# Eight conditioning sums moved from the second output projection to the small projections of a two-layer hybrid step

## The chip, the cores and the metric

The kernel runs on one core of a Trainium2 chip, as one program. The core has five engines with instruction streams of their own: TensorE (PE in the profile, PEld for its weight loads), VectorE (DVE), ScalarE (ACT), GpSimd (POOL) and SyncE (SP). They meet at semaphores. Sixteen DMA engines move data between HBM and the on-chip memory (SBUF); transfers are requested by SP, ACT and POOL. The metric is the device time of one execution in microseconds (us).

## The reference

One inference step through two layers for 128 context tokens and 256 latent tokens, all in float32, model width 1024. Layer 0 mixes tokens by a bidirectional mLSTM, layer 1 by a bidirectional Mamba-2 scan; a mixture of 16 experts follows each. What the change touches is the conditioning: each layer takes six vectors of 1024 (shift, scale and gate of the mixer and of the experts), for context and latent tokens apart, from one large product.

```python
for i in range(DEPTH):                      # 2 layers
    mp = (silu(c_ctx) @ ada_w[i] + ada_b[i]).reshape(6, D_MODEL)
    ms = (silu(c) @ ada_w[i] + ada_b[i]).reshape(-1, 6, 1, D_MODEL)
    hp = xp * (1.0 + mp[1]) + mp[0]
    hs = xs * (1.0 + ms[:, 1]) + ms[:, 0]
    yp, ys = mixer(hp), mixer(hs)           # mLSTM (i = 0) or Mamba-2 (i = 1)
    xp = layer_norm(ALPHA * xp + mp[2] * yp)
    xs = layer_norm(ALPHA * xs + ms[:, 2] * ys)
    ...                                     # experts, with mp[3..5], ms[3..5]
```

In the mLSTM layer q, k and v come from small block-diagonal projections (blocks of 4 by 4), and the gates from `concatenate([q, k, v]) @ w_gates`.

## The kernel before

The kernel holds everything in one `program`, with one function for each engine, and each engine runs its list in order. Most of SBUF is one tile, `arena`, cut into regions that are used again and again, so most rows of the profile read `arena<-arena`.

**The conditioning product** has 96 columns of 128 outputs (48 for each layer, `mod[:, l, j, v]`, v is 0 for context and 1 for latent). The first 16 are made on TensorE at the start. Each of the other 80 is a *sum* on VectorE: POOL requests a transposed weight block (`ada_wT[l, j]`, 128x1024, 512 KB) into one of four slots, and VectorE multiplies it by the conditioning row of each kind and adds up along the row, in two passes. `summed(place, n)` on VectorE does the next n sums, `columns(place)` on POOL requests their blocks, and `c_silu(place)` on ACT applies the Silu to the conditioning rows, which are loaded afresh in each *place*, since the space is lent. `COLUMNS` says how many sums each place has: 12 beside the first projection, 36 around the first output projection, 8 between the layers and 24 in the second output projection. POOL requests block i when sum i - 4 is done (the semaphore `summed`), and VectorE waits for it to land:

```python
for v in range(2):
    ins = ve.scalar_tensor_tensor(out=products, in0=c_slots[place][i % 4], scalar=1.0, in1=rows[:, v, :],
                                  op0=ALU.mult, op1=ALU.mult, accum_out=mod[:, l, j, v:v + 1])
```

`biased` then adds the bias to a finished range of columns.

**The small projections** of layer 0 go over 16 column blocks c (`for c in range(KE)`). On TensorE: the q, k and v matmuls of block c (L939, L943), then `gates(c - 1)`, which is three gate matmuls of the block before (L923) and three transposes of its v (L929). `gates(c)` waits for the copies of q, k and v of block c out of the matmul banks. ACT copies q and v (L1631, L1635), VectorE copies k (L2029) and the transposed v (L2031), in the order k of block c, v of block c. POOL builds the block-diagonal weights of block c by three multiplies (L1450), once the v matmul of block c - 2 is done. Six banks are used in turn.

**The second output projection** (`project_back("yB", ...)`) multiplies the gated result of layer 1 by 16 slabs of `b_w_out` (L648), which SP requests into a ring of six as slabs are used up; between them SP requests the first expert weights of layer 1 (1 MB each), once the gated result is complete. After the sixth step TensorE makes four rows of the gate vector (`gate_rows`, L672); each waits for a diagonal that VectorE makes from finished columns (`diagonals`, L2207), and the third and fourth diagonal wait until the first and second row are done, since there are two places for them. VectorE's order is: two diagonals, 12 sums, two diagonals, 2 sums, the mean square, 10 sums, bias, and then the mixing and normalizing of the result (`mixed`).

## Time and profile before

| | before |
|---|---|
| time, median of 3 runs (lowest to highest) | 1317.05 us (1315.32 to 1317.55) |
| the profiled execution: its own time | 1316.8 us |
| the profiled execution: span of the trace | 1314.5 us |
| PE busy | 1213.3 us (92%), 5148 instructions |
| DVE busy | 716.8 us (55%), 1537 instructions |
| ACT busy | 375.2 us (29%) |
| POOL busy | 216.1 us (16%) |
| chain that ended last, by engine | PE 65%, DVE 12%, DMA 9%, issue 8%, ACT 4% |

The page lists busy time of each engine over the span; the chain that ended last follows the program back from its end, at each step to what released it. The mean granted clock of TensorE in this execution was 0.951 of full speed. A busy share over the whole span mixes stages, so stages are read apart: the small projections lie at about 120 to 174 us of the trace, the second output projection at about 1026 to 1130 us.

### The profile page before, as it was taken

Reading aid. Unit: us, or ns where it says so; the run is one execution under the profiler, and the core shown is the slowest. Engines: PE = TensorE matmul, PEld = TensorE weight load, DVE = VectorE, ACT = ScalarE, POOL = GpSimd, SP = SyncE. Lnnn points to the kernel's source line nnn. Section 1 sums busy time; section 2 is a strip of 40 time slices with the busy share of each in tenths; the row PEclk is TensorE's granted clock in tenths of the full one; section 3 lists DMA queues with packets and bytes.
Section 4 is the critical chain, followed back from the end, with each engine's and each line's share of the span. In section 5 each row is a group of like instructions: output and inputs, shape, how many; then the busy total and the mean of one; then the engine's idle time right before and its main releaser. Section 6 shows DMA issues by size and latency. Waiting matters only on the chain.

```text
span 1314.5 us, 14623 instructions
## 1 busy us (share of the span) xinstructions
PE 1213.3 (92%) x5148; PEld 657.2 (50%) x5148; DVE 716.8 (55%) x1537; ACT 375.2 (29%) x813; POOL 216.1 (16%) x310
## 2 busy tenths in 40 slices
PE   6999989999999799899968899989999999899973
PEld 3555554664556344743324465656666543654321
DVE  0497355333385499541116895457886688452124
ACT  1444332122300000311115353444546310311121
POOL 5121300000010010000413301003333110010401
PEclk9999999889999899799998899999999999799997
DMA  9752003237597386299966532234434699199974
GB/s 380 248 202 80 1 1 117 76 123 213 223 380 238 119 349 243 78 408 425 426 262 258 205 131 66 96 112 156 137 121 150 231 360 407 48 370 419 424 290 144
DMA packets 76452, 286.49 MB, mean 218 GB/s; under 512 B 7660, under 2 KB 19180, under 8 KB 62684
## 3 DMA queue, kind: packets, MB, share of 16 engines
q1 hardware_dynamic: 42128, 185.35, 36.9%
q0 software_dynamic: 16784, 62.54, 13.0%
q10 hardware_dynamic: 17468, 37.67, 7.9%
q8 instruction: 41, 0.67, 0.2%
q14 instruction: 31, 0.25, 0.1%
HBM read 257.11 MB, written 28.43 MB: 217 GB/s over the span
## 4 chain that ended last, share of the span: by engine, by line
PE 65%; DVE 12%; DMA 9%; issue 8%; ACT 4%; SPq 1%; POOL 0%; ACTq 0%; POOLq 0%; DVEq 0%
PE bank L628 21%; PE bank L793 7%; PE bank L648 5%; PE bank L1009 4%; DMA ring<-in_moe_gu 4%; DVE arena L1993 4%; PE bank L1196 3%; PE bank L813 3%; PE bank L1045 2%; DVE arena L2566 2%; PE bank L897 2%; PE bank L939 2%; DMA ring<-in_b_w_out 1%; PE bank L1037 1%; PE bank L1229 1%
## 5 line engine op out<-in xcount | busy, mean ns | idle before, releaser
L628 PE MATMUL bank<-hT,ring 128*128 128x384 f32 x896 | 301.7, 498 | 7.4 <-ACT arena L1611 4.2
L628 PEld LDWEIGHTS bank<-hT,ring 128*128 128x128 f32 x896 | 173.2, 195 | 128.3 <-issue 10.1
L648 PE MATMUL bank<-ring,arena 128*128 128x512 f32 (+1 forms) x512 | 174.6, 606 | 9.0 <-DVE arena L2181 7.2
L1993 DVE SCALAR_TENSOR_TENSOR arena<-arena 128x1024 f32<-128x1024 f32 x112 | 148.3, 1324 | 19.5 <-DMA arena<-in_ada_wT 12.1
L2017 DVE SCALAR_TENSOR_TENSOR arena<-arena,par 128x388 f32<-128x388 f32 x160 | 99.5, 624 | 60.4 <-ACT arena L1611 55.5
L648 PEld LDWEIGHTS bank<-ring,arena 128*128 128x128 f32 (+1 forms) x512 | 72.6, 195 | 101.2 <-issue 86.0
L793 PE MATMUL bank<-arena,hT 128*64 128x512 f32 (+2 forms) x384 | 102.9, 614 | 4.8 <-issue 4.8
L1196 PE MATMUL bank<-hT,ring 128*128 128x384 f32 x256 | 97.6, 507 | 0.8 <-ACT arena L1611 0.8
L1538 POOL TENSOR_TENSOR arena<-arena 128x192 f32<-128x192 f32 x64 | 43.3, 707 | 209.0 <-PE bank L1229 154.2
L1443 POOL DMA_DIRECT2D arena<-in_ada_wT x74 | 39.1, 531 | 234.0 <-DVE arena L1993 227.4
L793 PEld LDWEIGHTS bank<-arena,hT 128*64 128x64 f32 (+2 forms) x384 | 33.2, 141 | 62.1 <-issue 62.0
L2638 DVE TENSOR_TENSOR arena<-arena 128x1024 f32<-128x1024 f32 x32 | 41.7, 1304 | 35.6 <-ACT arena L1883 35.6
L813 PE MATMUL bank<-arena 128*64 128x512 f32 (+2 forms) x272 | 58.3, 597 | 2.7 <-ACT arena L1741 2.7
L2389 DVE TENSOR_TENSOR arena<-arena,bank 128x256 f32<-128x256 f32 x16 | 6.7, 421 | 94.7 <-ACT arena L1737 94.7
L1009 PE MATMUL bank<-ring,arena 128*128 128x512 f32 x128 | 58.2, 614 | 0.0
L1196 PEld LDWEIGHTS bank<-hT,ring 128*128 128x128 f32 x256 | 44.7, 192 | 26.4 <-issue 8.7
L2566 DVE TENSOR_SCALAR arena<-arena 128x128 f32<-128x128 f32 x192 | 49.9, 328 | 4.0 <-PE bank L1229 4.0
L1993 DVE SCALAR_TENSOR_TENSOR arena<-arena,hT 128x1024 f32<-128x1024 f32 x36 | 44.1, 1224 | 4.1 <-DMA arena<-in_ada_wT 3.1
L1879 ACT ACTIVATE arena<-arena 128x768 f32<-128x768 f32 x32 | 27.0, 843 | 66.2 <-DVE arena L2566 66.2
L1485 POOL DMA_INDIRECT arena<-htok,tok_at x16 | 15.2, 950 | 164.9 <-PE bank L779 126.4
L1009 PEld LDWEIGHTS bank<-ring,arena 128*128 128x128 f32 x128 | 25.1, 198 | 31.3 <-issue 31.2
L897 PE MATMUL bank<-arena,hT 128*128 128x512 f32 x48 | 25.5, 696 | 15.2 <-DMA arena<-yg,slots 15.2
(420 smaller groups left out, 1659.5 us busy)
## 6 DMA issues: line engine op xcount, KB each, us to landing
arena<-in_moe_gu SPq DMA_DIRECT2D x50, 1024.0 KB, 13.7
arena<-in_ada_wT POOLq DMA_DIRECT2D x74, 512.0 KB, 6.4
arena<-in_moe_dn SPq DMA_DIRECT2D x28, 1024.0 KB, 14.9
ring<-in_b_w_in SPq DMA_DIRECT2D x40, 512.0 KB, 3.5
ring<-in_a_w_in SPq DMA_DIRECT2D x32, 512.0 KB, 6.9
ring<-in_moe_gu SPq DMA_DIRECT2D x14, 1024.0 KB, 16.0
arena<-acs_rows ACTq DMA_DIRECT2D x32, 384.0 KB, 3.5
yg<-arena ACTq DMA_DIRECT2D x18, 512.0 KB, 8.0
```

The source lines that it names most:

```text
L628: last = mm(keys[j][1][:, 0:T], w[:, k, P * j:P * j + P], hT[:, 4 * half + k, :], start=half == 0 and k == 0, stop=half == 1 and k == 3, s ...
L648: last = mm(keys[t][1][p:p + tokens.shape[1], :], tokens, w[:, j, :], start=k == 0, stop=k == KE - 1, skip_group_check=True)
L793: last = mm(ps[c:c + n, :], m_hg[:, q % 2, P * k + c:P * k + c + n], v3(held, 4)[:, j, :], start=k == 0, stop=k == KD - 1)
L813: last = mm(ps[c:c + n, :], m_aT[:, P * f + c:P * f + c + n], v3(held, 2)[:, f, 512 * h:512 * h + 512], start=f == 0, stop=f == 1)
L897: last = mm(ps[:, :], w_diag[:, t, i, :], m_y[:, i, t, 512 * half:512 * half + 512], start=i == 0, stop=i == 1)
L1009: last = mm(keys[t - 1][1][:, :], a_qT[:, KH * h + 2 * half + j, P * t:P * t + P], w[:, j, :], start=half == 0 and j == 0, stop=half == 1 ...
L1196: last = mm(ps[:, 0:T], v3(w, 4)[:, k % 4, P * (c % 2):P * (c % 2) + P], hT[:, k, :], start=k == 0, stop=k == KD - 1, skip_group_check=True)
L1538: ins = pl.tensor_tensor(out=b_xdt[c % 2][:, d, :, PH * h:PH * h + PH], in0=b_x[:, :, P * c + PH * h:P * c + PH * h + PH], in1=b_col[:, o: ...
L1993: ins = ve.scalar_tensor_tensor(out=products, in0=c_slots[place][i % 4], scalar=1.0, in1=rows[:, v, :], op0=ALU.mult, op1=ALU.mult, accum_ ...
L2017: last = ve.scalar_tensor_tensor(out=dst, in0=src[:, j:j + W_PAD - 2 * PAD], scalar=w(j), in1=dst, op0=ALU.mult, op1=ALU.add)
L2566: ins = ve.tensor_scalar(b_E[:, h, d, P * t:P * t + P], b_row[:, m % 3, h, P * t:P * t + P], b_col[:, at:at + 1], 0.0, ALU.add, ALU.min)
L2638: ve.tensor_tensor(out=e, in0=e, in1=b_cb[:, g % 2, d, :].unsqueeze(1).to_broadcast([P, 2, 512]), op=ALU.mult).then_inc(sem("w_ready"), 1)
```

## The change

Eight of the sums are done in a new place, in the small projections, and the second output projection keeps 16 of its 24. `COLUMNS` goes from (12, 36, 8, 24) to (12, 8, 36, 8, 16). The columns keep their order, so the eight new ones are columns 28 to 35 of layer 0, and all later places begin eight columns further on. The new place has three slots at the end of `arena` and lends `x_tok` (not yet loaded) for its rows and products. POOL requests its rows and first three blocks ahead of the diagonal weights of block 2, and the other five ahead of those of blocks 4, 6, 8, 10 and 12. VectorE does one sum behind the v copy of blocks 1, 3, 5, 7, 9, 11, 13 and 14. ACT gets one more Silu, behind the last convolution's.

```diff
-        c_slots = [[free(o + D * i) for i in range(4)] for o in (q_at + 3 * D, far_at)]
+        c_slots = [[free(o + D * i) for i in range(n)] for o, n in ((q_at + 3 * D, 4), (ARENA - 7 * D // 2, 3), (far_at, 4))]
...
-        COLUMNS = (12, 36, 8, 24)
+        COLUMNS = (12, 8, 36, 8, 16)
...
                     if i >= 4:
-                        pool.wait_ge(sem("summed"), i - 3)
+                        pool.wait_ge(sem("summed"), i + 1 - len(c_slots[place]))
...
             columns(0)
             for c in range(KE):
+                if c == 2:
+                    columns(1, 0, 3)
+                elif c % 2 == 0 and 4 <= c < 4 + 2 * (COLUMNS[1] - 3):
+                    columns(1, c // 2 + 1, c // 2 + 2)
                 if c >= 2:
                     pool.wait_ge(filled, group["vT", c - 2][1])
...
                 if c == 0:
                     conv_silu(KE - 1, a_cbuf[:, (KE - 1) % 2, :], a_cb(KE - 1), a_xc[:, KE - 1, :], "xc_ready")
+                    c_silu(1)
...
                 ps = await_bank(dve, "v", c)
                 ve.tensor_copy(a_v[:, :, P * c:P * c + P], v3(ps[:, 0:T], NT)).then_inc(read("v"), 1)
+                if c in (1, 3, 5, 7, 9, 11, 13, 14):
+                    summed(1, 1)
...
             diagonals(2, (0, 1))
-            summed(3, 12)
+            summed(4, 8)
             diagonals(2, (2, 3))
-            summed(3, 2)
+            summed(4, 2)
             ps = await_bank(dve, "single", 4)
             ve.tensor_scalar(rms, ps[:, 0:NT], float(D) / E2, EPS, ALU.mult, ALU.add).then_inc(read("single"), 1)
-            summed(3, 10)
-            biased(1, 24, 48)
+            summed(4, 6)
+            biased(1, 32, 48)
```

VectorE in the small projections, blocks 0 to 3, before (L2029 is a k copy, L2031 a v copy):

```order
L2029 COPY arena<-bank 128x384
L2031 COPY arena<-bank 128x3x128
L2029 COPY arena<-bank 128x384
L2031 COPY arena<-bank 128x3x128
L2029 COPY arena<-bank 128x384
L2031 COPY arena<-bank 128x3x128
L2029 COPY arena<-bank 128x384
L2031 COPY arena<-bank 128x3x128
```

and now (L2040 is a k copy, L2042 a v copy, L2004 x2 the two passes of one sum):

```order
L2040 COPY arena<-bank 128x384
L2042 COPY arena<-bank 128x3x128
L2040 COPY arena<-bank 128x384
L2042 COPY arena<-bank 128x3x128
L2004 SCALAR_TENSOR_TENSOR x_tok,mod<-arena,x_tok 128x1024 x2
L2040 COPY arena<-bank 128x384
L2042 COPY arena<-bank 128x3x128
L2040 COPY arena<-bank 128x384
L2042 COPY arena<-bank 128x3x128
L2004 SCALAR_TENSOR_TENSOR x_tok,mod<-arena,x_tok 128x1024 x2
```

A sum now stands between the v copy of block 1 and the k copy of block 2, and between those of blocks 3 and 4.

POOL around the same stage, before (L1443 are the requests of column blocks, L1450 the multiplies of the diagonal weights, three for each block, L1435 the conditioning rows):

```order
L1435 DMA arena<-in_c_rows 128x2048
L1443 DMA arena<-in_ada_wT 128x1024 x12
L1450 TENSOR_TENSOR arena<-arena 128x128 x48
L1435 DMA arena<-in_c_rows 128x2048
L1443 DMA arena<-in_ada_wT 128x1024 x36
```

and now (L1441, L1449 and L1460 in the same parts):

```order
L1449 DMA arena<-in_ada_wT 128x1024 x12
L1460 TENSOR_TENSOR arena<-arena 128x128 x6
L1441 DMA x_tok<-in_c_rows 128x2048
L1449 DMA arena<-in_ada_wT 128x1024 x3
L1460 TENSOR_TENSOR arena<-arena 128x128 x6
L1449 DMA arena<-in_ada_wT 128x1024
L1460 TENSOR_TENSOR arena<-arena 128x128 x6
L1449 DMA arena<-in_ada_wT 128x1024
L1460 TENSOR_TENSOR arena<-arena 128x128 x6
```

Requests now stand among the multiplies: rows and three blocks ahead of those of blocks 2 and 3, then one ahead of each further pair.

VectorE in the second output projection, before (L2207 are the diagonals, L1993 the passes of the sums, two for each, L2663 the mean square):

```order
L2207 TENSOR_TENSOR arena<-ident,mod 128x512 x2
L1993 SCALAR_TENSOR_TENSOR arena,mod<-arena,hT 128x1024 x4
L1993 SCALAR_TENSOR_TENSOR arena,mod<-hT 128x1024 x2
L1993 SCALAR_TENSOR_TENSOR arena,mod<-arena,hT 128x1024 x6
L1993 SCALAR_TENSOR_TENSOR arena,mod<-hT 128x1024 x2
L1993 SCALAR_TENSOR_TENSOR arena,mod<-arena,hT 128x1024 x6
L1993 SCALAR_TENSOR_TENSOR arena,mod<-hT 128x1024 x2
L1993 SCALAR_TENSOR_TENSOR arena,mod<-arena,hT 128x1024 x2
L2207 TENSOR_TENSOR arena<-ident,mod 128x512 x2
L1993 SCALAR_TENSOR_TENSOR arena,mod<-arena,hT 128x1024 x4
L2663 TENSOR_SCALAR sm<-bank 128x3
```

and now (L2220, L2004 and L2676):

```order
L2220 TENSOR_TENSOR arena<-ident,mod 128x512 x2
L2004 SCALAR_TENSOR_TENSOR arena,mod<-arena,hT 128x1024 x4
L2004 SCALAR_TENSOR_TENSOR arena,mod<-hT 128x1024 x2
L2004 SCALAR_TENSOR_TENSOR arena,mod<-arena,hT 128x1024 x6
L2004 SCALAR_TENSOR_TENSOR arena,mod<-hT 128x1024 x2
L2004 SCALAR_TENSOR_TENSOR arena,mod<-arena,hT 128x1024 x2
L2220 TENSOR_TENSOR arena<-ident,mod 128x512 x2
L2004 SCALAR_TENSOR_TENSOR arena,mod<-arena,hT 128x1024 x4
L2676 TENSOR_SCALAR sm<-bank 128x3
```

The second pair of diagonals now stands behind 16 passes (eight sums) instead of 24 (twelve).

## Rows read from the trace of the kernel before

**Rows 1.** Busy time (us) by stretch: small projections, second output projection.

```profile
core 0: us, PE busy (x) PEld busy (x) DVE busy (x) ACT busy (x) POOL busy (x), PEclk, DMA share, GB/s
120.00:172.00 52.00, 50.23 (x263) 26.75 (x262) 19.88 (x38) 19.28 (x41) 16.36 (x42) 1.00 0.04 11
...
1026.00:1130.00 104.00, 100.60 (x401) 44.66 (x399) 78.31 (x135) 20.41 (x45) 10.55 (x20) 1.00 0.76 294
```

**Rows 2.** Chain that ended last, small projections: start us, us, what.

```profile
128.11 0.78 PE bank L923 x6
...
129.37 1.29 PE bank L939 x4
...
131.31 0.78 PE bank L923 x6
...
170.97 1.16 issue
172.13 0.85 PE bank L923 x6
```

**Rows 3.** Timeline of VectorE, small projections: start us, us, instruction [idle before].

```profile
129.41 0.56 DVE L2031 COPY arena<-bank 128x384 f32<-128x384 f32 x1 [2.18 <-PE bank L929]
129.88 0.55 DVE L2029 COPY arena<-bank 128x384 f32<-128x384 f32 x1
...
171.48 0.55 DVE L2029 COPY arena<-bank 128x384 f32<-128x384 f32 x1
```

**Rows 4.** Timeline of VectorE, second output projection: passes of sums, diagonals.

```profile
1058.11 1.22 DVE L1993 SCALAR_TENSOR_TENSOR arena<-arena,hT 128x1024 f32<-128x1024 f32 x1
...
1060.64 1.22 DVE L1993 SCALAR_TENSOR_TENSOR arena<-hT 128x1024 f32<-128x1024 f32 x1
...
1065.71 1.29 DVE L2207 TENSOR_TENSOR arena<-ident,mod 128x512 f32<-128x512 f32 x2
```

**Rows 5.** Timeline of POOL, second output projection: column requests, first and last of eleven.

```profile
1060.91 0.53 POOL L1443 DMA_DIRECT2D arena<-in_ada_wT  x1 [2.01 <-DVE arena L1993]
...
1091.97 0.53 POOL L1443 DMA_DIRECT2D arena<-in_ada_wT  x1 [3.01 <-DVE arena L1993]
```

**Rows 6.** Timeline of POOL: multiplies of the diagonal weights.

```profile
93.61 5.46 POOL L1450 TENSOR_TENSOR arena<-arena 128x128 f32<-128x128 f32 x6
...
128.20 1.11 POOL L1450 TENSOR_TENSOR arena<-arena 128x128 f32<-128x128 f32 x3 [2.90 <-PE bank L943]
```

**Rows 7.** Timeline of VectorE between the layers: a pass beside POOL's long multiplies.

```profile
716.00 3.25 DVE L1993 SCALAR_TENSOR_TENSOR arena<-arena 128x1024 f32<-128x1024 f32 x1
```

**Rows 8.** Timeline of ACT: a v copy (L1635), a Silu of conditioning rows (L1616).

```profile
124.96 0.48 ACT L1635 ACTIVATE arena<-bank 128x384 f32<-128x384 f32 x1
...
1027.52 1.91 ACT L1616 ACTIVATE hT<-hT 128x2048 f32<-128x2048 f32 x1 [0.46 <-ACT arena L1868]
```

**Rows 9.** Timeline of TensorE, second output projection: gate rows (L672), projection (L648).

```profile
1062.87 1.98 PE L672 MATMUL bank<-arena,ones 128*128 128x512 f32 x4
1066.46 1.98 PE L672 MATMUL bank<-arena,ones 128*128 128x512 f32 x4 [1.60 <-DVE arena L2207]
...
1075.09 33.60 PE L648 MATMUL bank<-ring,arena 128*128 128x512 f32 x112
1110.35 9.06 PE L648 MATMUL bank<-ring,arena 128*128 128x512 f32 x36 [1.66 <-DMA ring<-in_b_w_out]
```

**Rows 10.** Chain that ended last, second output projection: the last slab.

```profile
1091.86 18.45 DMA ring<-in_b_w_out
```

**Rows 11.** Busy time of the stretch with the most transfers (columns as in rows 1).

```profile
1060.00:1112.00 52.00, 48.60 (x170) 19.76 (x166) 43.11 (x75) 3.88 (x6) 5.80 (x11) 1.00 1.02 421
```

**Rows 12.** Timeline of VectorE, second output projection: a wait of the mixing for TensorE.

```profile
1119.46 0.75 DVE L2235 SCALAR_TENSOR_TENSOR arena<-bank,sm,arena 128x512 f32<-128x512 f32 x1 [2.64 <-PE bank L648]
```

**Rows 13.** Busy time by stretch (columns as in rows 1), and TensorE's timeline in the second.

```profile
802.00:810.00 8.00, 6.54 (x23) 3.84 (x22) 4.16 (x7) 0.98 (x2) 0.00 (x0) 1.00 0.00 1
...
994.00:1002.00 8.00, 7.72 (x44) 5.36 (x45) 5.07 (x15) 3.13 (x7) 3.90 (x5) 0.79 0.50 174
...
994.28 1.13 PE L1179 MATMUL bank<-arena 128*128 128x128 f32 x8 [1.95 <-ACT arena L1868]
```

More of the change, by code:

```diff
@@ L210, in program, with column_slot @@
         e_at = later + NT * E2 + 2 * E2 + ZT * T + 3 * 2 * T + 2 * NT * P + T + 9 * 64
-        c_rows = [v3(a, 2) for a in (free(q_at, 2 * D), free(far_at + 5 * D, 2 * D), free(e_at, 2 * D), hT_free[:, 0:2 * D])]
-        c_products = (free(q_at + 2 * D), free(far_at + 4 * D), free(e_at + 3 * D), free(KE * T + 2 * D))
-        c_slots = [[free(o + D * i) for i in range(4)] for o in (q_at + 3 * D, far_at)]
+        c_rows = [v3(a, 2) for a in (free(q_at, 2 * D), x_tok.rearrange("p t c -> p (t c)")[:, 0:2 * D], free(far_at + 5 * D, 2 * D), free(e_at, 2 * D), hT_free[:, 0:2 * D])]
+        c_products = (free(q_at + 2 * D), x_tok[:, 2, :], free(far_at + 4 * D), free(e_at + 3 * D), free(KE * T + 2 * D))
+        c_slots = [[free(o + D * i) for i in range(n)] for o, n in ((q_at + 3 * D, 4), (ARENA - 7 * D // 2, 3), (far_at, 4))]
         c_slots.append([free(o) for o in (later - D, later + 2 * P * KD, e_at - T - 9 * 64 - 2 * NT * P - 2 * T, e_at + 2 * D)])
         c_slots.append([free(gone_at), free(gone_at + D), hT_free[:, 2 * D:3 * D], free(ARENA - 12 * MSLAB)])
-        COLUMNS = (12, 36, 8, 24)
+        COLUMNS = (12, 8, 36, 8, 16)
         column_of = [(place, l, j) for place, (l, j) in zip(
-            [p for p in range(4) for _ in range(COLUMNS[p])], [divmod(2 * KD + i, 48) for i in range(80)])]
+            [p for p, n in enumerate(COLUMNS) for _ in range(n)], [divmod(2 * KD + i, 48) for i in range(80)])]
         COLUMN_SEMS = ("pool_in0", "pool_in1", "pool_in2", "xc_in0")
         def column_landed(i):
-            moe = (32, 32, 32, 16 * (NPAIR // 2))[i % 4] if i >= sum(COLUMNS[0:2]) else 0
+            moe = (32, 32, 32, 16 * (NPAIR // 2))[i % 4] if i >= sum(COLUMNS[0:3]) else 0
             return sem(COLUMN_SEMS[i % 4]), 16 * (i // 4 + 1) + moe
+        def column_slot(i):
+            place = column_of[i][0]
+            own = c_slots[place]
+            return own[(i - sum(COLUMNS[0:place])) % len(own)]
         def columns_in(l, j):
-            return 16 * len(range(j, sum(COLUMNS[0:2 + 2 * l]), 4))
+            return 16 * len(range(j, sum(COLUMNS[0:3 + 2 * l]), 4))
         def rows_landed(l, t):
@@ L1278, in weights @@
                 elif l == 0 and m == 5:
-                    sp.wait_ge(sem("summed"), sum(COLUMNS[0:2]))
+                    sp.wait_ge(sem("summed"), sum(COLUMNS[0:3]))
                 elif l == 0 and m == 9:
@@ L1439, in columns @@
                     if i >= 4:
-                        pool.wait_ge(sem("summed"), i - 3)
-                    if place == 1 and i % 4 == 0:
+                        pool.wait_ge(sem("summed"), i + 1 - len(c_slots[place]))
+                    if place == 2 and i % 4 == 0:
                         pool.wait_ge(sem("out_mn"), 32)
-                    pool.dma_start(c_slots[place][i % 4], i_["ada_wT"][l, j]).then_inc(column_landed(i)[0], 16)
+                    pool.dma_start(column_slot(i), i_["ada_wT"][l, j]).then_inc(column_landed(i)[0], 16)
             columns(0)
             for c in range(KE):
+                if c == 2:
+                    columns(1, 0, 3)
+                elif c % 2 == 0 and 4 <= c < 4 + 2 * (COLUMNS[1] - 3):
+                    columns(1, c // 2 + 1, c // 2 + 2)
                 if c >= 2:
@@ L1519, in _ @@
                 pool.wait_ge(sem(f"out{s}"), 16 * OUT_C)
-            columns(1)
+            columns(2)
             moe(0)
@@ L1523, in _ @@
                 pool.wait_ge(*rows_landed(0, t))
-            columns(2, 0, 4)
+            columns(3, 0, 4)
             new_x(1, range(NT))
@@ L1527, in _ @@
             pl.memset(b_pre.rearrange("p k t -> p (k t)"), 0.0).then_inc(sem("pads"), 1)
-            columns(2, 4)
-            pool.wait_ge(sem("summed"), sum(COLUMNS[0:3]))
+            columns(3, 4)
+            pool.wait_ge(sem("summed"), sum(COLUMNS[0:4]))
             def xdt(c):
@@ L1559, in _ @@
             pool.wait_ge(filled, group["in", 3 * KE - 1][1])
-            columns(3)
+            columns(4)
             moe(1)
@@ L1932, in _ @@
             new_state(7)
-            c_silu(3)
+            c_silu(4)
             for c in range(10, KE):
@@ L1992, in summed @@
                     for v in range(2):
-                        ins = ve.scalar_tensor_tensor(out=products, in0=c_slots[place][i % 4], scalar=1.0, in1=rows[:, v, :],
+                        ins = ve.scalar_tensor_tensor(out=products, in0=column_slot(i), scalar=1.0, in1=rows[:, v, :],
                                                       op0=ALU.mult, op1=ALU.mult, accum_out=mod[:, l, j, v:v + 1])
@@ L2500, in _ @@
             diagonals(0)
-            summed(1, 20)
+            summed(2, 20)
             biased(0, 28, 48)
-            biased(1, 0, 16)
+            biased(1, 0, 24)
             mixed(0, "yA")
@@ L2506, in _ @@
             modulated(1)
-            summed(2, 4)
+            summed(3, 4)
             ps = await_bank(dve, "single", 3)
@@ L2616, in _ @@
                 if 6 <= c < 10:
-                    summed(2, 1)
+                    summed(3, 1)
                 if c == 10:
-                    biased(1, 16, 24)
+                    biased(1, 24, 32)
                 if c == 4:
```

8 lines of the change are left out of this document (4 added, 4 removed).

## The prediction

> **What bounds the kernel now.** I read the busy time by stretch first. In the small projections (120 to 172 us) TensorE is busy for 50.23 of 52 us while VectorE works 19.88; in the second output projection (1026 to 1130 us) TensorE is busy for 100.60 of 104 us while VectorE works 78.31 [rows 1]. So TensorE sets both stages, and a sum on VectorE costs or gives back only what it makes TensorE wait. The most that the second stage can give back is TensorE's idle time there, 104 - 100.60 = 3.4 us, however many sums leave it; the first has almost no idle time.
>
> The chain of waits says why there is so little in the first: its steady loop is TensorE alone. The gate matmuls of one column block start at 128.11, the q, k, v matmuls of the block after next at 129.37, and the next block's gate matmuls at 131.31 [rows 2]: a period of 3.20 us. Between these VectorE does two copies. It takes the v copy of block 1 at 129.41 (after 2.18 us of idling) and, right behind it, the k copy of block 2 at 129.88, for 0.55 us [rows 3]. The gate matmuls of block 2 need that k copy. What to see here is the slack, not the idle share. How long TensorE takes to go on after a k copy is read at the end of the stage: there the copy started at 171.48 and ended at 172.03 [rows 3], and the last gate matmuls start at 172.13 [rows 2], so 0.10 us. In the loop they could have started at 129.88 + 0.55 + 0.10 = 130.53 and did start at 131.31: 0.78 us of slack. The 2.18 us of idling lie ahead of the v copy, where VectorE waits for TensorE, and a sum that is written behind the v copy can't use them.
>
> **Eight sums in the small projections.** Two sums start at 1058.11 and 1060.64: one (two passes of 128x1024 with their waits) takes 2.53 us [rows 4]. The order on VectorE puts each behind the v copy of blocks 1, 3, 5, 7, 9, 11, 13 and 14 and ahead of the k copy of the next block. Every such k copy comes 2.53 us later, the gate matmuls behind it 2.53 - 0.78 = 1.75 us later. Nothing behind catches this up: the matmuls of the next blocks are queued behind the gate matmuls on TensorE, and VectorE then waits for their transposes. Seven sums cost 7 x 1.75 = 12.3 us. The eighth stands ahead of the k copy of block 15, where TensorE already idled for 1.16 us and was released by that very copy [rows 2], so it costs its full 2.53 us. Together 14.8 us. The bounds: two passes alone, without the waits around them, are 2 x 1.22 = 2.44 us, so no cheaper than 8 x (2.44 - 0.78) = 13.3 us while the order holds; no dearer than 8 x 2.53 = 20.2 us, if the slack vanished everywhere. I take 14.8, since each term has its row.
>
> **POOL in that stage.** The change also puts five of the eight column loads into POOL's loop over blocks, at blocks 4, 6, 8, 10 and 12, ahead of the three multiplies that build that block's diagonal weights. Each load waits for the sum three places back; queued behind it are those multiplies, and TensorE waits for them. After the sum that ended at 1060.64 POOL issued its load at 1060.91 for 0.53 us [rows 4, 5]; three multiplies take 1.11 us [rows 6]. So the weights are ready 0.27 + 0.53 + 1.11 = 1.91 us after the sum, about 2.0 with the 0.10 us hand-over. TensorE asks for them after the k copy (0.55 + 0.10) and one run of gate matmuls (129.37 - 128.11 = 1.26), 1.91 us after the sum. That is a tie: between 0 and 0.2 us for each of five, and I take 0.3 us in all. The first three loads and the conditioning rows are issued ahead of this stage, while the transfers have room, and cost nothing.
>
> The rows show what happens when such multiplies run beside VectorE's passes: six took 5.46 us between the convolutions, three take 1.11 us in the loop [rows 6], and a sum's pass took 3.25 us instead of 1.22 beside POOL's long multiplies [rows 4, 7]. The Trainium skill (SBUF — State Buffer, "Who interferes with whom") states it as a rule: a VectorE instruction with two SBUF inputs contends with a GpSimd instruction that reads SBUF, and the trace agrees (3.25 beside 1.22 us). Here POOL waits for the sum before it multiplies, so I add nothing; were the three multiplies to fall into every sum, the price would be 8 x 1.11 = 8.9 us (a rival below).
>
> **ACT.** One more Silu over 128x2048 comes into its queue behind block 15's convolution, 1.91 us [rows 8]. Behind it stand the copies of q and v of block 1; the v copy began at 124.96 for 0.48 us [rows 8] and would end at 127.35, ahead of the gate matmuls that need it (131.31 - 3.20 = 128.11). TensorE's work hides it with 0.8 us to spare; without that cover it would cost up to 1.9 us once.
>
> **Eight sums fewer in the second output projection.** Two stalls of TensorE are there to be had. (a) The gate rows: their first two are done at 1064.85, the last two start at 1066.46 after 1.60 us of waiting for VectorE [rows 9], whose diagonals stand behind twelve sums and start at 1065.71 [rows 4]. Behind eight sums VectorE would be there 10.1 us earlier, and then waits for the first gate row (1062.87 plus half of 1.98, some 1063.9 [rows 9]); its first diagonal takes about 0.65 us (half of the pair's 1.29 [rows 4]) and is ready at 1064.6, before TensorE has ended the second row. All of 1.60 us goes. (b) The last weight slab: TensorE waits 1.66 us for it before 1110.35 [rows 9]; asked for at 1091.86, it took 18.45 us to land [rows 10] in a stretch where the transfers run at 421 GB/s with all 16 engines full [rows 11]. Since POOL asks for the next column when a sum ends, eleven of the 24 columns are asked for from 1060.91 to 1091.97 [rows 5], inside that stretch. With 16 columns, twelve are asked for before it, so four remain: seven fewer of 0.52 MB, 3.7 MB, 8.7 us of transfer at that rate. The slab would then land near 1100, and TensorE wants it at 1108.7 - 1.6 = 1107.1. All of 1.66 us goes too. Bounds: nothing (if the expert weights that are loaded beside it take the freed room first) to 3.4 us (all idle time). I take 1.60 + 1.66 = 3.3. The other 17 us that leave VectorE are worth nothing: after the sums it waited 2.64 us for TensorE anyway [rows 12].
>
> **The sum.** 14.8 + 0.3 - 3.3 = 11.8 us more than the profiled execution's 1316.8 us (span 1314.5): 1328.6. That execution stands 0.25 us under the median of the runs, 1317.05; I predict **1328.6 us**, 0.9% slower.
>
> **Rivals.**
> - *The sums hide in the small projections.* This ends on the other side. For it: VectorE idles 2.18 us in each 3.20, in two periods far more than a sum. Against it: the order, and a slack of 0.78 us. If TensorE didn't wait for the late k copies, only the gain is left: 1316.8 - 3.3 = 1313.5 us. The sign turns where a sum's stall falls under 3.3 / 8 = 0.41 us, that is, where the slack is 2.1 us and not 0.78. I give it 4%; a stall just at that point (no change) 2%.
> - *The second stage gives nothing back.* The slab stays late, because the freed transfer time goes to the expert weights queued ahead of it, and the diagonals' wait on the first gate row takes the place of the sums' wait: 1316.8 + 15.1 = 1331.9 us. For it: transfers are full there. Against it: SyncE's requests are the same as before and in the same order, only POOL's shrink. 12%.
> - *POOL's multiplies fall into the sums.* 1328.6 + 8.9 = 1337.5 us. Against it: POOL's order, worked out above. 5%.
> - *TensorE's clock.* In these 52 us the granted clock was 1.00, that is 2.4 GHz [rows 1]. Eight waits of 1.75 us come into it. At 994.28 TensorE had waited 1.95 us, and in the 8 us from 994 the mean granted clock was 0.79, part of it at 1.2 GHz: 8 x 0.21 = 1.7 us of work lost. From 802 on it idled 1.46 us of 8 in two short waits and kept 1.00 [rows 13]. If every new wait had the former's price, 8 x 1.7 = 13.6 us: 1342 us. The Trainium skill (TensorE: Matmul & The Clock Gate, "What's actually happening") says that the throttled state is the default and activity lifts it; the drop at 994 agrees. Since 1.75 us of waiting is followed by over 6 us of dense matmuls, I give it 7%.
>
> **How the numbers follow.** The sum as worked out holds 70%, with 1325 to 1331 as its own range (the stall per sum from 1.6 to 1.9 us, the gain from 2 to 3.4 us, POOL from 0 to 1). The nothing-back case lies just above it; with it and the lower parts of the two dear cases 1324 to 1335 holds eight in ten. What a measurement of this kernel can tell from no change is about 0.2%, 2.6 us. Faster by more than that 4%, within it 2%, slower 94%.
>
> **What would show it.** Right: the period from one odd block to the next grows from 6.40 to about 8.15 us, with TensorE waiting some 1.75 us for the k copy; the stage ends 15 us later; the 1.60 and 1.66 us waits in the second output projection are gone; everything between is shifted and not changed. Wrong: periods still of 6.40 us (the sums hid), TensorE waiting for POOL's multiplies, a granted clock under 1.00 between 120 and 187 us, or a slab wait that is still there near 1120.

## The result, and the profile after

The changed kernel takes 1334.58 us (median of 6 runs, 1328.79 to 1345.54), against 1314.39 us for the kernel before beside it on the same chip: a ratio of 1.0168 (95% interval 1.0137 to 1.0199). It is slower, as forecast, but by 20 us (by the medians; 22 by the ratio) and not by 12. The sum of the prediction, 1328.6 us, is about what the fastest of these runs shows. The profiled execution took 1337.25 us, with a span of 1335.5 us at a mean granted clock of 0.940. Its page, busy time of each engine:

```profile
PE 1224.7 (92%) x5148; PEld 661.6 (50%) x5148; DVE 716.7 (54%) x1537; ACT 376.9 (28%) x814; POOL 217.1 (16%) x311
```

TensorE is busy for 11.4 us more than the 1213.3 us of before, with the same 5148 instructions. A new wait would add idle time; this is work that took longer.

First the timeline of TensorE in the small projections of the changed kernel: start us, us, instruction, [idle before it]. L929 are gate matmuls, L945 q and k matmuls, L960 the rows made of the gates, L1015 the output gate's projection.

```profile
127.02 0.85 PE L929 MATMUL bank<-arena,gates_w 128*32 128x384 f32 x6
...
128.18 1.46 PE L945 MATMUL bank<-arena 128*128 128x384 f32 x4
...
132.03 0.85 PE L929 MATMUL bank<-arena,gates_w 128*32 128x384 f32 x6 [1.75 <-issue]
...
133.41 2.87 PE L945 MATMUL bank<-arena 128*128 128x384 f32 x4
...
142.25 0.85 PE L929 MATMUL bank<-arena,gates_w 128*32 128x384 f32 x6 [1.75 <-issue]
...
183.13 0.85 PE L929 MATMUL bank<-arena,gates_w 128*32 128x384 f32 x6 [1.75 <-issue]
...
191.35 0.85 PE L929 MATMUL bank<-arena,gates_w 128*32 128x384 f32 x6 [1.75 <-issue]
...
196.37 1.50 PE L929 MATMUL bank<-arena,gates_w 128*32 128x384 f32 x6 [3.70 <-issue]
...
199.81 5.28 PE L960 MATMUL bank<-arena,pick 96*4 96x384 f32 x8 [1.11 <-DVE arena L2046]
...
227.34 16.54 PE L1015 MATMUL bank<-ring,arena 128*128 128x512 f32 x32
```

The waits are those of the forecast: seven of 1.75 us, and 3.70 us before the last gate matmuls, which is 2.54 us more than the 1.16 us of before [rows 2]. What the forecast doesn't have stands behind them. The q and k matmuls behind the first wait take 2.87 us, the same four a block earlier 1.46. The gate matmuls at 183.13 and 191.35 are 8.22 us apart, those at 132.03 and 142.25 are 10.22, and so are all up to 183.13 (51.10 us for five). Behind the long wait everything is slower again: 1.50 us for the gate matmuls that take 0.85 elsewhere. The busy time by stretch says why (the number behind POOL's is the granted clock, then DMA share and GB/s):

```profile
120.00:187.00 67.00, 55.53 (x240) 29.14 (x239) 31.64 (x57) 17.73 (x36) 19.82 (x47) 0.87 0.14 47
194.00:216.00 22.00, 18.52 (x56) 11.44 (x57) 12.59 (x25) 4.25 (x4) 0.00 (x0) 0.53 0.00 1
```

Before, the first stretch had a clock of 1.00 [rows 1]; now it is 0.87, since the 1.2 GHz level comes back for a part of five of the periods, and from the long wait to about 215 us TensorE works at that level almost throughout (0.53).

The output gate's projection, the L1015 above, starts at 227.34 us. The same matmuls stand in the timeline of the kernel before at 198.76, the gate matmuls of blocks 1 and 2 at 128.04 and 131.24:

```profile
128.04 0.85 PE L923 MATMUL bank<-arena,gates_w 128*32 128x384 f32 x6
...
131.24 0.85 PE L923 MATMUL bank<-arena,gates_w 128*32 128x384 f32 x6
...
198.76 16.40 PE L1009 MATMUL bank<-ring,arena 128*128 128x512 f32 x32
```

The projection is 28.6 us later. At 127.02, by contrast, the changed kernel was 1.02 us ahead of the row at 128.04. (The chain of [rows 2] puts the same gate matmuls at 128.11 and 131.31; times from two views shouldn't be subtracted from each other.) So the stage costs 29.6 us in this execution, where the forecast had 15.1. Then the second output projection, timeline of TensorE (L678 gate rows, L654 projection):

```profile
1088.63 3.96 PE L678 MATMUL bank<-arena,ones 128*128 128x512 f32 x8
...
1099.24 41.99 PE L654 MATMUL bank<-ring,arena 128*128 128x512 f32 x148
```

Both waits of [rows 9] are gone: the gate rows come in one piece, and the last 148 matmuls run without the 1.66 us stop. The gate rows start 25.76 us later than before (1088.63 against 1062.87), the projection ends 21.82 us later (1099.24 + 41.99 against 1110.35 + 9.06). The stage gives back 3.94 us; the forecast had 3.3.

Between the two stages one more piece moves: over the routing of layer 0's experts the shift falls by 3.4 us, with the same instructions, at a clock of 0.88 in 540 to 580 us against 0.80 in the same stretch of the kernel before (514 to 554 us there). That piece is no effect of the edit: in the second profile of the same kernel, below, the shift rises there by 3.5 us.

### The profile page after: what moved, and what is told of

It reads as the page before. It is cut to its first block, busy times and chain, and to the rows that moved or that the text cites. A ratio compares the mean times of both kernels' runs of the same rounds, so it can differ in the third digit from the quotient of the medians.

```text
span 1335.5 us, 14633 instructions
## 1 busy us (share of the span) xinstructions
PE 1224.7 (92%) x5148; PEld 661.6 (50%) x5148; DVE 716.7 (54%) x1537; ACT 376.9 (28%) x814; POOL 217.1 (16%) x311
## 4 chain that ended last, share of the span: by engine, by line
PE 66%; DVE 11%; DMA 9%; issue 8%; ACT 4%; POOL 1%; SPq 1%; ACTq 0%; POOLq 0%; DVEq 0%
PE bank L634 18%; PE bank L654 8%; PE bank L799 7%; PE bank L1015 4%; DMA ring<-in_moe_gu 4%; DVE arena L2004 3%; PE bank L1202 3%; PE bank L819 3%; DMA arena<-in_ada_wT 2%; DVE arena L2579 2%; PE bank L903 2%; PE bank L982 2%; PE bank L945 2%; PE bank L1051 2%; PE bank L1043 1%
## 5 line engine op out<-in xcount | busy, mean ns | idle before, releaser
L654 PE MATMUL bank<-ring,arena 128*128 128x512 f32 (+1 forms) x512 | 174.2, 606 | 7.2 <-DVE arena L2194 7.2
L2004 DVE SCALAR_TENSOR_TENSOR arena<-arena 128x1024 f32<-128x1024 f32 x112 | 148.7, 1327 | 18.6 <-DMA arena<-in_ada_wT 11.1
L654 PEld LDWEIGHTS bank<-ring,arena 128*128 128x128 f32 (+1 forms) x512 | 72.7, 195 | 98.8 <-issue 87.1
L1449 POOL DMA_DIRECT2D arena<-in_ada_wT x76 | 40.4, 534 | 279.1 <-DVE arena L2004 235.4
L1015 PE MATMUL bank<-ring,arena 128*128 128x512 f32 x128 | 58.3, 615 | 0.0
L1015 PEld LDWEIGHTS bank<-ring,arena 128*128 128x128 f32 x128 | 25.1, 198 | 31.5 <-issue 30.3
L1235 PE MATMUL bank<-arena 128*64 128x128 f32 x512 | 35.9, 283 | 2.8 <-DVE arena L2651 2.8
```

What stands on the lines that cost most here:

```text
L654: last = mm(keys[t][1][p:p + tokens.shape[1], :], tokens, w[:, j, :], start=k == 0, stop=k == KE - 1, skip_group_check=True)
L1015: last = mm(keys[t - 1][1][:, :], a_qT[:, KH * h + 2 * half + j, P * t:P * t + P], w[:, j, :], start=half == 0 and j == 0, stop=half == 1 ...
L2004: ins = ve.scalar_tensor_tensor(out=products, in0=column_slot(i), scalar=1.0, in1=rows[:, v, :], op0=ALU.mult, op1=ALU.mult, accum_out=mod ...
```

## The experiments

**The same kernel again.**

> The changed kernel itself once more, for a second profile. If the drop of the granted clock behind the 1.75 us waits decides the time, the periods of 10.2 us and of 8.2 us need not fall on the same blocks again, and the runs scatter between about 1327 us (few drops) and 1345 us (drops everywhere); the waits themselves stay at 1.75 us. If something fixed is behind the 10.2 us, the same five periods have it again and the runs agree within 0.3%.

Measured: 1334.07 us (1331.77 to 1341.26; ratio 1.0157, interval 1.0127 to 1.0188). The second profile, of an execution of 1332.66 us, has the waits of 1.75 us, but this loop (timeline of TensorE; then stretches):

```profile
133.33 0.85 PE L929 MATMUL bank<-arena,gates_w 128*32 128x384 f32 x6 [1.75 <-issue]
...
141.86 0.85 PE L929 MATMUL bank<-arena,gates_w 128*32 128x384 f32 x6 [1.75 <-issue]
...
189.25 1.50 PE L929 MATMUL bank<-arena,gates_w 128*32 128x384 f32 x6 [3.69 <-issue]
```

```profile
120.00:187.00 67.00, 52.33 (x264) 27.28 (x262) 37.76 (x67) 21.01 (x42) 19.84 (x47) 1.00 0.14 48
187.00:197.00 10.00, 6.64 (x16) 1.60 (x17) 4.57 (x10) 0.00 (x0) 0.00 (x0) 0.50 0.00 0
```

Here the clock stays at 1.00 through the loop, the period is 8.53 us (133.33 to 141.86), and only behind the long wait does the clock fall to 0.50. So the clock fell behind the long wait in both profiles, in the loop of short ones in one of the two. Nothing fixed makes the 10.22 us; the runs spread by 0.7%, not by 0.3. The period is 0.31 us over 8.22; that is POOL's part, below.

**TensorE kept busy in all the waits.** Matmuls that nobody reads are put ahead of the wait; the sums, copies and real matmuls are those of the changed kernel.

```diff
             def gates(c):
+                for _ in range(5 if c == KE - 1 else 2 if c and c % 2 == 0 else 0):
+                    mm(banks[7][:, 0:T], ident[:, :], a_xc[:, c, :], start=True, stop=True)
                 pe.wait_ge(read("qT"), c + 1)
```

> The changed kernel with matmuls added that nobody reads: two of 128x128 by 384 columns ahead of the gate matmuls of each even block from 2 on, five ahead of those of block 15, so that TensorE works in the 1.75 us (3.70 us) in which it waits for the k copy. Nothing else changes, and the output is the same. Clock theory: the period of two blocks goes from 10.2 us to about 8.2, the granted clock stays at 1.00 to the end of the stage, and the kernel takes 1320 to 1329 us although TensorE does 17 matmuls more. Rival (the period is set by something other than the clock, such as VectorE's or ACT's copies becoming slower): the period stays near 10.2 us and the time at 1333 to 1337 us, or a little above since TensorE has more to do.

The added matmuls are 19 (38 records of the trace), not 17 as the expectation counts them. Measured: 1324.79 us (ratio 1.0063, interval 1.0038 to 1.0088), 0.94% less than the changed kernel beside it by the ratios (1.0157), 9.3 us by the medians: 9 to 12 us. Timeline of TensorE (L923 are the added matmuls, L931 the gate matmuls), and stretches:

```profile
131.19 1.45 PE L923 MATMUL bank<-arena,ident 128*128 128x384 f32 x4
133.10 0.85 PE L931 MATMUL bank<-arena,gates_w 128*32 128x384 f32 x6 [0.46 <-issue]
...
141.63 0.85 PE L931 MATMUL bank<-arena,gates_w 128*32 128x384 f32 x6 [0.46 <-issue]
...
189.01 0.85 PE L931 MATMUL bank<-arena,gates_w 128*32 128x384 f32 x6 [0.47 <-issue]
...
215.77 16.24 PE L1017 MATMUL bank<-ring,arena 128*128 128x512 f32 x32
```

```profile
120.00:187.00 67.00, 62.81 (x298) 33.63 (x297) 37.80 (x67) 21.01 (x42) 19.84 (x47) 1.00 0.14 48
187.00:207.00 20.00, 18.14 (x102) 13.03 (x100) 13.79 (x27) 4.54 (x5) 0.00 (x0) 1.00 0.00 1
```

The gate matmuls come 8.53 us apart, as in the profile above: TensorE waits for VectorE just as long, and only what it does meanwhile is different. The period by itself decides nothing, since the second profile of the changed kernel has it without the added matmuls. The stage's end does: the last gate matmuls take 0.85 us and not 1.50, the clock is 1.00 until 207 us, and from the last gate matmuls to the output gate's projection (L1017) it takes 26.76 us, against 30.97 in the first profile of the changed kernel, 29.35 in the second, and 26.63 in the kernel before. With the time inside the range that was expected of it, the clock theory holds; the added work costs less than it gives back.

**Only the last wait filled, and only the seven short ones.** The same edit, with `5 if c == KE - 1 else 0`, and with `2 if c and c % 2 == 0 else 0`.

> The changed kernel with five matmuls that nobody reads in the last wait alone (3.70 us, ahead of the gate matmuls of block 15); the seven waits of 1.75 us stay idle. It divides what the filling of all the waits gave back (9 to 12 us). If the long wait alone brings the clock down: no low clock from there to the output gate's projection, and 3 to 5 us less than the changed kernel, 1329 to 1331 us. If the seven short waits bring it down, the low stretch stays, at the same place or inside the loop, and the time is that of the changed kernel within 1.5 us.

> The changed kernel with the filling matmuls in the seven waits of 1.75 us alone; the 3.70 us wait before the last gate matmuls stays idle. With what filling the last wait alone gave it divides the effect: if the long wait brings the clock down at the stage's end, a low stretch starts there again (1.50 us for the last gate matmuls in place of 0.85), none stands inside the loop, and the time lies 3 to 5 us over that of the kernel with all waits filled: 1327 to 1331 us. Rival (the sum of the short waits is what brings it down at the end): the clock stays at 1.00 past the long wait, and the time is that with all waits filled, some 1324 us.

Measured: 1328.58 us for the last wait alone (ratio 1.0105, interval 1.0074 to 1.0136), 1330.35 us for the short ones alone (1.0124, 1.0099 to 1.0150). Stretches of the first, then of the second:

```profile
120.00:172.00 52.00, 42.31 (x190) 21.84 (x188) 26.47 (x47) 15.13 (x31) 14.87 (x36) 0.90 0.15 51
...
187.00:217.00 30.00, 24.87 (x142) 17.37 (x143) 18.53 (x40) 8.08 (x12) 0.00 (x0) 0.98 0.00 1
```

```profile
120.00:172.00 52.00, 48.73 (x233) 25.94 (x232) 28.09 (x51) 16.04 (x33) 17.88 (x44) 1.00 0.18 61
...
187.00:217.00 30.00, 25.82 (x126) 16.85 (x127) 15.91 (x38) 7.95 (x11) 0.00 (x0) 0.80 0.00 1
```

Timeline of TensorE in the second, the last gate matmuls:

```profile
188.16 1.50 PE L931 MATMUL bank<-arena,gates_w 128*32 128x384 f32 x6 [3.70 <-issue]
```

With the last wait filled, the stage's end is at 0.98 and the loop falls (0.90); with the short ones filled, the loop is at 1.00 and the clock falls behind the long wait (1.50 us for the last gate matmuls; 0.80 in the stretch). The 0.80 alone would say little: the kernel before has 0.83 in the same stretch, from a drop that begins later, at about 193 us. So either can fall without the other, and the profiles show them apart. From the last gate matmuls to the output gate's projection the first takes 25.17 us, the second 28.10. Each ratio is against the kernel before on the chip of that run. Against the changed kernel's 1.0157 the first edit takes off 0.52%, the second 0.33%, the two in one kernel 0.94%: they add up, as far as intervals of 0.3% either way can tell (that of the second edit by itself overlaps the changed kernel's).

**The eighth sum taken elsewhere**, to where VectorE waits for ACT's softplus.

```diff
-                if c in (1, 3, 5, 7, 9, 11, 13, 14):
+                if c in (1, 3, 5, 7, 9, 11, 13):
                     summed(1, 1)
...
+            summed(1, 1)
             dve.wait_ge(sem("softplus_ln"), 1)
```

> The changed kernel with its eighth sum taken from behind the v copy of block 14 to the place where VectorE waits 3.06 us for the softplus; the other seven stay. The wait before the last gate matmuls goes from 3.70 to 1.16 us, which takes off 2.54 us. Clock theory: the drop to 0.50 behind that wait is gone or comes later, as in the kernel before, and 3 to 5 us go with it: 5.5 to 7.5 us less than the changed kernel, 1327 to 1329 us. Rival (the clock falls at the stage's end by the many short waits, not by the long one): the drop stays and only the 2.54 us go: 1331 to 1332 us.

Measured: 1327.29 us (ratio 1.0097, interval 1.0068 to 1.0127), 0.60% under the changed kernel's 1.0157: some 8 us, with 5 or 6 either way, for a wait that is 2.54 us shorter. Timeline of TensorE, and the stretch behind:

```profile
193.80 0.85 PE L929 MATMUL bank<-arena,gates_w 128*32 128x384 f32 x6 [1.16 <-issue]
```

```profile
187.00:217.00 30.00, 23.64 (x143) 16.75 (x141) 19.64 (x40) 8.73 (x12) 0.00 (x0) 0.97 0.00 1
```

The wait is the 1.16 us of before, and the stretch behind it has a clock of 0.97, where the first profile of the changed kernel has 0.66 in the same stretch (0.53 from 194 to 216 us). From the last gate matmuls to the output gate's projection it takes 26.5 us. In the five profiles in which the wait of 3.70 us is left idle it takes 28.1 to 31.0, 1.6 to 4.4 us more, in four of the five more than the 2.54 us by which the eighth sum lengthens the wait itself.

**POOL's loads behind the multiplies.** The call of `columns` for blocks 4 to 12 moves from the head of POOL's loop to its end.

```diff
-                elif c % 2 == 0 and 4 <= c < 4 + 2 * (COLUMNS[1] - 3):
-                    columns(1, c // 2 + 1, c // 2 + 2)
...
                 ins.then_inc(sem("bd_ready"), 1)
+                if c % 2 == 0 and 4 <= c < 4 + 2 * (COLUMNS[1] - 3):
+                    columns(1, c // 2 + 1, c // 2 + 2)
```

> The changed kernel with POOL's five column loads behind the multiplies of their block instead of ahead of them. In the second profile of the changed kernel a period of two blocks with such a load took 8.53 us and the last, without one, 8.22. POOL theory: all take 8.22 us, the stage is 5 x 0.31 = 1.6 us shorter, the 0.2 us wait of TensorE behind the multiplies is gone, and the time is 1331 to 1333 us. Rival (the load isn't what those 0.31 us come from): periods of 8.53 us as they were, and the time within 1 us of the changed kernel.

Measured: 1329.86 us (ratio 1.0121, interval 1.0083 to 1.0159). The time alone doesn't settle it, since its interval overlaps that of the changed kernel. The timeline of TensorE does:

```profile
132.63 0.85 PE L929 MATMUL bank<-arena,gates_w 128*32 128x384 f32 x6 [1.75 <-issue]
...
140.84 0.85 PE L929 MATMUL bank<-arena,gates_w 128*32 128x384 f32 x6 [1.75 <-issue]
```

The period is 8.21 us; the 0.31 us came from POOL's loads standing ahead of the multiplies, 1.6 us in five periods.

**All 24 sums left in the second output projection**, with the eight in the small projections as well (the last eight there repeat sums made before).

```diff
-        COLUMNS = (12, 8, 36, 8, 16)
+        COLUMNS = (12, 8, 36, 8, 24)
```

> The changed kernel with all 24 sums in the second output projection again (the last eight repeat sums made before), and the eight in the small projections as well. It undoes the part that takes work away and keeps the part that adds it. If the second output projection gave back 3.3 to 4.1 us through the gate rows' wait (1.60 us) and the last slab's wait (1.66 us), both waits come back there and the kernel takes 3 to 4 us more than the changed kernel, some 1338 us. Rival (the fewer sums gave nothing, and the shift in that stage is the clock's): the same time as the changed kernel within 1.5 us.

Measured: 1335.42 us (ratio 1.0151, interval 1.0116 to 1.0186). The expected rise of 3 to 4 us isn't in the time, whose interval is 9 us wide. In the timeline of TensorE the waits are back:

```profile
1079.44 1.98 PE L678 MATMUL bank<-arena,ones 128*128 128x512 f32 x4
1083.23 1.98 PE L678 MATMUL bank<-arena,ones 128*128 128x512 f32 x4 [1.81 <-DVE arena L2220]
...
1123.70 1.98 PE L654 MATMUL bank<-ring,arena 128*128 128x512 f32 x4 [0.36 <-DMA ring<-in_b_w_out]
1127.43 9.06 PE L654 MATMUL bank<-ring,arena 128*128 128x512 f32 x36 [1.74 <-DMA ring<-in_b_w_out]
```

The waits make 1.81 + 0.36 + 1.74 = 3.91 us. From the first gate rows (1079.44) to the end of the projection the stage takes 57.05 us, against 52.60 in the changed kernel and 56.54 in the kernel before. So the gain of some 4 us is shown in the trace, and its size lies under what the times of these two kernels can tell apart.

**A half of a sum in every block.** One pass behind each v copy from block 1 to 14, the eighth sum in the softplus wait.

```diff
-                if c in (1, 3, 5, 7, 9, 11, 13, 14):
-                    summed(1, 1)
+                if 1 <= c <= 14:
+                    summed_pass(1, (c - 1) % 2)
```

> The changed kernel with its sums in halves: one pass (1.22 us, some 1.27 with the gap behind it) behind the v copy of every block from 1 to 14, and the eighth sum where VectorE waits 3.06 us for the softplus. Slack theory: a k copy comes 1.27 us late and not 2.53, so TensorE waits 1.27 - 0.78 = 0.49 us in each of 14 blocks, 6.9 us in all in place of 14.8, with up to 1.6 us for POOL: about 8 us less than the changed kernel by the waits alone, and waits as short as these leave the clock at 1.00 to the stage's end, which takes off some 3 us more and up to 10: 1316 to 1323 us. Rival (each sum costs what it costs, wherever the halves stand): 1333 to 1336 us as the changed kernel.

Measured: 1352.41 us (ratio 1.0294, interval 1.0261 to 1.0327), far outside both expectations. Timeline of TensorE, then of POOL:

```profile
131.46 0.85 PE L929 MATMUL bank<-arena,gates_w 128*32 128x384 f32 x6 [0.48 <-issue]
...
136.59 2.92 PE L945 MATMUL bank<-arena 128*128 128x384 f32 x4 [3.80 <-POOL arena L1460]
```

```profile
134.82 0.58 POOL L1449 DMA_DIRECT2D arena<-in_ada_wT  x1 [9.85 <-DVE x_tok L2018]
135.42 2.18 POOL L1460 TENSOR_TENSOR arena<-arena 128x128 f32<-128x128 f32 x6
```

The gate matmuls wait 0.48 us, as the slack says. But a sum now ends a block later, at 134.5 instead of about 131, and POOL holds the multiplies of block 4 behind the load that waits for it: 3.80 us of waiting for TensorE, at low clock afterwards (2.92 us for the q and k matmuls). It is the tie of the prediction's part on POOL, one load ahead of three multiplies, with the load now tied to a sum that ends a block later; the expectation left that out. With POOL's loads behind the multiplies, as above:

> The sums in halves behind the v copies of blocks 1 to 14 and the eighth in the softplus wait, as in the split kernel, with POOL's column loads behind the multiplies of their block, so that TensorE's waits of 3.80 us for those multiplies have no cause. Slack theory: waits of 0.48 us before 14 runs of gate matmuls, a period of two blocks of 6.40 + 2 x 0.49 = 7.4 us, the stage 7 us longer than in the kernel before; granted clock 1.00 through the stage, as waits as short as these didn't bring it down; with the 3.9 us that the second output projection gives back some 3 us more than the kernel before: 1315 to 1321 us. Rival (a sum costs what it costs): 1325 us or more. Second rival (waits of 0.48 us bring the clock down too): a clock under 1.00 before the last gate matmuls, and 1322 us or more.

Measured: 1320.53 us (ratio 1.0046, interval 1.0026 to 1.0066). Timeline of TensorE:

```profile
131.14 0.85 PE L929 MATMUL bank<-arena,gates_w 128*32 128x384 f32 x6 [0.48 <-issue]
...
180.24 0.85 PE L929 MATMUL bank<-arena,gates_w 128*32 128x384 f32 x6 [2.43 <-issue]
...
182.68 5.28 PE L960 MATMUL bank<-arena,pick 96*4 96x384 f32 x8 [1.11 <-DVE arena L2062]
```

Halving the lateness of a k copy takes the wait from 1.75 to 0.48 us, where 0.49 was expected (0.23 in five blocks, in which POOL's multiplies had already held TensorE up a little). The second rival, that waits of 0.48 us bring the clock down, isn't borne out: the last gate matmuls take 0.85 us as at full clock. But the slack theory's clock of 1.00 to the stage's end isn't either: the last wait, 2.43 us behind the fourteenth half sum, is followed by gate rows of 5.28 us (2.74 us in the kernel with the eighth sum elsewhere).

**The sums between the k copy and the v copy.** The same eight sums in the same blocks, two lines further up.

```diff
                 ve.tensor_copy(a_kT[:, c, :], ps[:, 0:T]).then_inc(read("kT"), 1)
+                if c in (1, 3, 5, 7, 9, 11, 13, 14):
+                    summed(1, 1)
                 ps = await_bank(dve, "v", c)
                 ve.tensor_copy(a_v[:, :, P * c:P * c + P], v3(ps[:, 0:T], NT)).then_inc(read("v"), 1)
-                if c in (1, 3, 5, 7, 9, 11, 13, 14):
-                    summed(1, 1)
```

> The same eight sums in the small projections, each placed between the k copy and the v copy of its block instead of behind the v copy. Slack theory: in the kernel before the k copy of block 2 ends at 130.43 us and the v copy of the next period comes 3.20 us after the one at 129.41, at 132.61; a sum of 2.53 us started at 130.43 ends at 132.96, so the v copy and the next k copy come about 0.35 us late, within the 0.78 us of slack. No waits of 1.75 us, no drop of the clock, and the gain of the second output projection (3.3 to 4.1 us) is left: about 3 to 4 us less than the kernel before, some 1311 to 1314 us. Rival (the eight sums themselves cost, by their reading of SBUF beside TensorE's copies, or TensorE waits for the v copy's bank instead): the stage is longer by 8 x 0.35 = 2.8 us or more, and the time within 1 us of the kernel before or above it.

Measured: 1309.99 us (1305.12 to 1317.90, 12 runs), a ratio of 0.9962 (interval 0.9940 to 0.9984): the only version here that is faster than the kernel before, by 0.38% or 5 us, where 3 to 4 were expected. Timeline of VectorE (L2040 k copy, L2004 a pass, L2044 v copy), timeline of TensorE, and its stretch:

```profile
126.76 0.55 DVE L2040 COPY arena<-bank 128x384 f32<-128x384 f32 x1
127.22 1.21 DVE L2004 SCALAR_TENSOR_TENSOR x_tok<-arena,x_tok 128x1024 f32<-128x1024 f32 x1
...
129.75 0.56 DVE L2044 COPY arena<-bank 128x384 f32<-128x384 f32 x1
130.22 0.55 DVE L2040 COPY arena<-bank 128x384 f32<-128x384 f32 x1
```

```profile
128.12 0.85 PE L929 MATMUL bank<-arena,gates_w 128*32 128x384 f32 x6
...
131.32 0.85 PE L929 MATMUL bank<-arena,gates_w 128*32 128x384 f32 x6
...
172.73 0.85 PE L929 MATMUL bank<-arena,gates_w 128*32 128x384 f32 x6 [1.69 <-issue]
```

```profile
120.00:172.00 52.00, 50.31 (x264) 26.84 (x262) 38.36 (x69) 21.01 (x42) 20.01 (x47) 1.00 0.18 61
```

The sum now lies in the 2.18 us in which VectorE waited for TensorE's transposes, the next k copy still comes in time, and the gate matmuls stand 3.20 us apart as before. VectorE works 38.36 us of 52 in place of 19.88 [rows 1], and TensorE notices it only before the last gate matmuls, where it waits 1.69 us and not 1.16. In this profile all from the small projections to the end of the output gate's projection costs some 0.4 us more than before, where the rival had 2.8 or more, and the second output projection gives back 3.94, so the edit is worth some 3.5 us by the trace. Another 4.2 us go in the routing of layer 0's experts, which the edit doesn't touch, and are no gain of it.

## Why the forecast came out 6 us low

The time came out 6 us above the forecast; the difference to the kernel before, 20 us by the medians, is 8 above the 11.8 of the forecast, since the kernel before took 1314.39 us beside it. The wide range, 1324 to 1335 us, just holds the measured 1334.58, but its upper part stood in the main for a second stage that gives nothing back, which is not what happened.

*The waits* were right. A sum of 2.53 us behind the v copy against a slack of 0.78 us: 1.75 us was forecast and seven waits of 1.75 us are in the trace; the eighth cost 2.54 us for 2.53. The half sums (0.48 us for 0.49) and the sums between the copies (none in the loop) confirm the slack from two more sides. The period shows a little more than the wait: without POOL's load it is 8.22 us and not 8.15, so a sum costs 1.82 us. The slack was taken as 131.31 - 130.53 from two views; in the timeline the gate matmuls stand at 131.24, which makes it 0.71 and the stall 1.82. Seven of these and 2.54 are 15.3 us for the forecast's 14.8.

*POOL's tie* was mis-sized: 0.3 us was taken for five loads, and it was 5 x 0.31 = 1.6, beyond the 0 to 1 us that the range allowed. A tie of two chains that are each some 2 us long was resolved to a tenth of a microsecond by rows of another stage; here POOL's load takes 0.58 us (134.82 in the kernel with half sums) and not 0.53, which is a part of it.

*The second output projection* gave back 3.94 us for 3.3; both waits went as described. They are 1.60 + 1.66 = 3.26 us; the profile of the kernel before lists no wait for the rest.

*TensorE's clock* is the step that failed. The sum, 14.8 + 0.3 - 3.3, has nothing for it, and as a rival it was put aside with "Since 1.75 us of waiting is followed by over 6 us of dense matmuls, I give it 7%". The waits do bring the clock down, and the prediction's own sign of being wrong, a clock under 1.00 between 120 and 187 us, is there (0.87). In the profiled execution five periods of 10.22 us in place of 8.53 make 5 x 1.69 = 8.5 us, and between the last gate matmuls (24.24 us later than before, 196.37 against 172.13 [rows 2]) and the output gate's projection (28.6 us later) lie 4.3 us more, 12.8 us in all. With 15.3 for the waits and 1.6 for POOL that makes 29.7, the stage's 29.6 us but for rounding. The price that the rival gave, 13.6 us, is near this by luck: it was eight times 1.7, and the trace has five drops of 1.7 and one dearer one. The reason given against it, dense matmuls behind each wait, had only the row at 802 behind it, where the clock outlasted two waits in 8 us with 1.46 us of idling; the row at 994, where a wait of 1.95 us went with a clock of 0.79 [rows 13], was the nearer one to 1.75 us. And not all eight waits are of 1.75 us: by the prediction's own terms the last is 1.16 + 2.53 = 3.69 us, beyond both rows, and it was never weighed by itself.

How firmly each part is shown differs. Behind the long wait the clock fell in all five profiles that leave 3.70 us idle, and in none of the three that fill it or shorten it to 1.16. In the loop it is less sure. Of the six profiles with seven unfilled waits of 1.75 us, three have the low clock (0.87, 0.87 and 0.90 in 120 to 172 us) and three don't; none of the five with no wait over 0.8 us there (the kernel before among them) has it. The ratio with all waits filled, 1.0063, against that with the last alone, 1.0105, points the same way, just clear of the noise. Why the same loop falls in one execution and not in the next stays open, and so does how many executions of the changed kernel have it; that is one reason for times that spread from 1328.79 to 1345.54 us, and the profiles show no more.

By terms, without the clock: 1316.8 + 15.3 + 1.6 - 3.9 = 1329.8 us. In the profile of the kernel with all waits filled the terms hold to the tenth: its small projections, to the output gate's projection, cost 17.0 us for 15.3 + 1.6, and its second output projection gives back 3.9. Yet its median is 1324.79 us. These 5 us lie outside the two stages and stay open; the profile doesn't settle them, since it comes from the slowest of its eight runs (1332.18 us).

*Everything between* was not just shifted: over the routing of layer 0's experts the shift moved by -4.2 to +3.5 us between profiles of kernels that are identical there. The forecast's own range for its likeliest case (1325 to 1331 us) had no room for that.

## What to carry to other kernels

Before work goes into an engine's idle time, look which side of the wait that idle time is on: here a sum behind the v copy cost 1.75 us of waiting, and two lines further up nothing in the loop, and the whole change went from 1.6% slower to 0.4% faster by that. Price a new wait of TensorE twice, by its length and by the clock behind it; near the length of waits that the profile already shows at a low clock, the second part can be as large as the first, and a few matmuls that nobody reads tell the two apart. A request that waits for a result shouldn't stand in a queue ahead of work that the bounding engine needs.

## What was not expected of the hardware

- Nineteen matmuls that nobody reads made the program 9 to 12 us faster, with VectorE's results as late as they were.
- The low clock in the loop repeated itself with the period of two blocks, which it lengthens from 8.53 to 10.22 us, or was absent altogether, in the same code; in the profile with the last wait filled it was there for three periods and then gone. The Trainium skill (TensorE: Matmul & The Clock Gate, "What's actually happening") says that the point at which the clock changes varies from run to run of one kernel; the two profiles of the changed kernel agree, and differ by more than a point in time: one loop has the drop in five periods (0.87), the other in none (1.00).
